# Expert feed-forward of a mixture-of-experts step: one wait per weight unit for both halves of the weights, and the slot product issued behind the next weight split

## What was changed

On PE the wait for the high half at the head of a unit and the wait for the low half after eight of its twelve matmuls become one wait for the low half at the head (the low half is made from the high one, so the high one is there too). The twelve matmuls run in another order within the unit, row block by row block. On DVE the two `slots_y` calls of an expert move from ahead of the low half of unit j+3 to the end of step j. Counts and shapes of all instructions but the waits stay.

```diff
-                pe.wait_ge(ex_hi, e * EU + (j + 1))
+                pe.wait_ge(ex_lo, e * EU + (j + 1))
                 n = unit_of(j, following)
                 h = n // 8 if n < 16 else 2 + (n - 16) // 4
                 kts = KT if h < 2 else FT
-                k0 = 2 * (n % 8 if h < 2 else n % 4)
-                xh, xl = (xhi, xlo) if h < 2 else (hthi, htlo)
                 for b in range(2):
-                    k = k0 + b
-                    for left in (xh, xl):
+                    k = 2 * (n % 8 if h < 2 else n % 4) + b
+                    hi, lo = (xhi[:, k, :], xlo[:, k, :]) if h < 2 else (hthi[:, k, :], htlo[:, k, :])
+                    for left, ring in ((hi, ehi), (hi, elo), (lo, ehi)):
                         for c in range(2):
                             w = 1024 * b + 512 * c
-                            nc.tensor.matmul(pu[0:SLOTS, 2 * (h % 2) + c, :], left[:, k, :], ehi[:, j % AHEAD, w:w + 512],
-                                             start=k == 0 and left is xh, stop=False)
-                pe.wait_ge(ex_lo, e * EU + (j + 1))
-                for b in range(2):
-                    k = k0 + b
-                    for c in range(2):
-                        w = 1024 * b + 512 * c
-                        last = nc.tensor.matmul(pu[0:SLOTS, 2 * (h % 2) + c, :], xh[:, k, :], elo[:, j % AHEAD, w:w + 512],
-                                                start=False, stop=k == kts - 1)
+                            last = nc.tensor.matmul(pu[0:SLOTS, 2 * (h % 2) + c, :], left, ring[:, j % AHEAD, w:w + 512],
+                                                    start=k == 0 and left is hi and ring is ehi,
+                                                    stop=k == kts - 1 and left is lo)
                 last.then_inc(ex_mm, 1)
...
@@ vector_program, expert(e, following), for j in range(EU)
                 if j == (18 if following else 16):
                     turned_lo(htlo[:, 4:8, :], hthi[:, 4:8, :], TURNS * e + 5, 1)
-                if j in ((21, 23) if following else (19, 23)):
-                    slots_y(e, int(j == 23), j + 1)
                 if following or j + AHEAD < EU:
                     unit_lo(e, j + AHEAD)
                 if j == 10:
                     turned_lo(htlo[:, 0:4, :], hthi[:, 0:4, :], TURNS * e + 4, 0)
...
                     turned_lo(xlo[:, 4 * g:4 * g + 4, :], xhi[:, 4 * g:4 * g + 4, :], TURNS * e + (6 + g), g % 2)
                 if not following and j == 12:
                     one_hot()
+                if j in ((21, 23) if following else (19, 23)):
+                    slots_y(e, int(j == 23), j + 1)
```

## The computation

```python
gate, idx = lax.top_k(aff.T, cap)
xe = xt[idx]
hid = jax.nn.silu(jnp.einsum('ecd,edf->ecf', xe, w_g)) * jnp.einsum('ecd,edf->ecf', xe, w_u)
ye = jnp.einsum('ecf,efd->ecd', hid, w_d) * gate[..., None].astype(xe.dtype)
out = jnp.zeros_like(xt).at[idx.reshape(-1)].add(ye.reshape(-1, D_MODEL))
```

## The kernel as it stood

| | |
|---|---|
| time, median of 3 runs | 3080.68 us (3080.47 to 3080.94) |
| time of the profiled execution | 3080.94 us |
| its span in the profile | 3079.2 us |
| PE busy | 2965.9 us, 96% |
| PE weight load busy | 2509.8 us, 82% |
| DVE busy | 2168.0 us, 70% |
| ACT busy | 1418.1 us, 46% |
| chain of waits that ended last | PE 86%, DVE 5%, DMA 5% |
| matmuls on `ehi` (L1143) and `elo` (L1150), share of that chain | 23% and 12% |

### Profiler output for the unedited kernel

How to read it: one execution, slowest core, us unless ns; L and a number is a source line. 1 busy time by engine, 2 the same in 40 slices (tenths; PEclk the granted TensorE clock), 3 DMA queues, 4 the chain that set the end, 5 groups by cost and what they waited for, 6 DMA issues and landing times.

```text
span 3079.2 us, 50658 instructions
## 1 busy us (share of the span) xinstructions
PE 2965.9 (96%) x20078; PEld 2509.8 (82%) x20078; DVE 2168.0 (70%) x2407; ACT 1418.1 (46%) x1627; POOL 325.7 (11%) x448
## 2 busy tenths in 40 slices
PE   5999999999999999999999998799999999999997
PEld 4899999989999999989999997466666666666665
DVE  5778876566666666674244334899999999999997
ACT  3223333333333333333122222477777777777775
POOL 0011210111101111110011111000100000001000
PEclk9999999999999999999999999899999999999998
DMA  9544433554545444453345434899999999999995
GB/s 402 228 145 130 138 121 100 186 191 170 203 165 196 179 184 180 176 189 120 116 175 181 134 120 164 316 375 398 385 376 389 393 393 393 392 390 379 378 402 175
DMA packets 131269, 756.45 MB, mean 246 GB/s; under 512 B 17552, under 2 KB 27840, under 8 KB 56656
## 3 DMA queue, kind: packets, MB, share of 16 engines
q1 hardware_dynamic: 98832, 636.54, 53.8%
q0 software_dynamic: 32272, 117.53, 12.2%
HBM read 686.87 MB, written 60.58 MB: 243 GB/s over the span
## 4 chain that ended last, share of the span: by engine, by line
PE 86%; DVE 5%; DMA 5%; ACT 1%; issue 1%; POOL 0%; DVEq 0%; SPq 0%; POOLq 0%; ACTq 0%
PE pu L1143 23%; PE pu L1150 12%; PE pu L770 10%; PE pu L771 10%; PE pu L772 10%; PE pu L852 3%; PE pu L854 3%; PE pu L855 3%; PE pt L749 2%; PE pt L952 2%; DMA raw<-in_w_ada 2%; PE ps L855 1%; PE ps L854 1%; PE ps L852 1%; PE ps L930 1%
## 5 line engine op out<-in xcount | busy, mean ns | idle before, releaser
L2309 DVE TENSOR_TENSOR elo<-ering,ehi 128x2048 fp32r<-128x2048 f32 x384 | 871.8, 2287 | 93.2 <-ACT ehi L1544 89.3
L1544 ACT CAST ehi<-ering 128x2048 fp32r<-128x2048 f32 x384 | 731.3, 1912 | 242.2 <-PE pu L1150 242.0
L770 PE MATMUL pu<-hhi,whi 128*128 128x320 f32 x2144 | 679.7, 317 | 7.1 <-DVE hlo L2060 5.6
L772 PE MATMUL pu<-hhi,wlo 128*128 128x320 f32 x2144 | 663.3, 309 | 0.0
L771 PE MATMUL pu<-hlo,whi 128*128 128x320 f32 x2144 | 663.1, 309 | 0.0
L770 PEld LDWEIGHTS pu<-hhi,whi 128*128 128x128 f32 x2144 | 403.7, 188 | 16.4 <-issue 9.9
L771 PEld LDWEIGHTS pu<-hlo,whi 128*128 128x128 f32 x2144 | 403.9, 188 | 1.6
L772 PEld LDWEIGHTS pu<-hhi,wlo 128*128 128x128 f32 x2144 | 403.3, 188 | 0.0
L1143 PE MATMUL pu<-ehi,xhi 128*80 128x512 f32 x1024 | 320.7, 394 | 0.0
L1143 PE MATMUL pu<-ehi,xlo 128*80 128x512 f32 x1024 | 319.7, 393 | 0.0
L1150 PE MATMUL pu<-elo,xhi 128*80 128x512 f32 x1024 | 277.4, 392 | 0.0
(11 more groups left out here) (382 smaller groups left out, 4536.9 us busy)
## 6 DMA issues: line engine op xcount, KB each, us to landing
ering<-in_w_experts SPq DMA_DIRECT2D x384, 1024.0 KB, 9.3
raw<-in_w_ada SPq DMA_DIRECT2D x96, 1024.0 KB, 7.7
blocks<-in_w_in SPq DMA_DIRECT2D x72, 512.0 KB, 3.9
raw<-in_w_in SPq DMA_DIRECT2D x34, 1024.0 KB, 5.0
raw<-in_w_attn_out SPq DMA_DIRECT2D x16, 1024.0 KB, 5.7
raw<-in_w_out SPq DMA_DIRECT2D x16, 1024.0 KB, 4.9
gates_tanh<-th POOLq DMA_DIRECT2D x32, 320.0 KB, 2.4
gl<-gates_tanh POOLq DMA_DIRECT2D x32, 320.0 KB, 3.5
```

The costliest lines, as they stand in the source:

```text
L770: nc.tensor.matmul(o, whi[:, dk, w:w + 128], hi[:, kt, cols], start=kt == 0, stop=False)
L772: last = nc.tensor.matmul(o, wlo[:, dk, w:w + 128], hi[:, kt, cols], start=False, stop=kt == kts - 1)
L1544: nc.scalar.copy(ehi[:, j % AHEAD, :], ering[:, slot, :]).then_inc(ex_hi, 1)
L2309: nc.vector.tensor_tensor(elo[:, j % AHEAD, :], ering[:, slot, :], ehi[:, j % AHEAD, :].bitcast(F32), ALU.subtract).then_inc(ex_lo, 1)
```

## On the chip

Slower: a run takes 0.57% more time than it did.

The kernel after takes 3098.08 us (median of 4 runs, 3097.16 to 3099.49) against 3080.57 us before: a ratio of 1.0057 with a 95% interval of 1.0039 to 1.0075, so 12 to 23 us slower. The profiled execution took 3094.01 us. Run again beside a newer set of runs of the kernel before, the kernel after was slower by a ratio of 1.0048 (1.0034 to 1.0062).

The account below looks back on a forecast made before the run. The prediction took TensorE to set the pace, with nothing to gain. It added 5.7 us for the moved slot product and about 0.6 us for tight places, 6.3 us in sum, giving 3087.0 us, between 3082.0 and 3092.0.

Parts of the forecast that it names:

- nothing to gain: In the expert loop TensorE is busy for all 68.00 us, so the change has no time to remove.
- the slot product: At the next expert's unit 0, the moved product delays TensorE's first weight load by 0.38 us an expert, 5.7 us.
- where the low half is latest: Unit 18, 0.17 us left: moved wait costs at most 0.1 us, nothing elsewhere; about 0.6 us for tight places.
- light ones: Units 0 to 6 of an expert, in which DVE was said to catch up; no size of their own.

## Review

### Why the prediction was wrong: a late low half in unit 3 that the head wait uncovered

The change cost 17.5 us when first measured (3098.08 against 3080.57 us, ratio 1.0057, interval 1.0039 to 1.0075) and 14.2 us when the kernel was run again. The forecast was 3087.0 us, a slowdown of 6.3 us, and a range up to 3092.0. The direction was right; the size was not.

In what follows a unit is one of the 24 portions of an expert's weights, numbered 0 to 23, with twelve matmuls each; its head is its first matmul. The period is the distance between the heads of unit 0 of successive experts. High and low half are the two parts into which ACT and DVE split a unit's weights.

**The main cause.** Two stalls of TensorE, about equally dear, once in each of the 15 experts that another follows, lengthen the expert loop from 68.09 to 68.98 us. At unit 3 the single wait at the head makes TensorE stand until the low half is done, which a table load of 1.28 us on ACT makes late. At unit 0 TensorE needs the slot product of the expert before, which DVE now computes only after the unit's low half and a turned low half. With only the two waits of a unit made into one, the kernel took 3086.21 us against 3081.19 us (ratio 1.0016, interval 1.0007 to 1.0025; period +0.41 us, all at unit 3). With only the slot products moved behind the next low half, it took 3086.98 us (ratio 1.0019, 1.0010 to 1.0028; period +0.43 us, all at unit 0). With only the order of the matmuls changed the difference was not resolved (ratio 1.0004, 0.9995 to 1.0013; period +0.09 us). The three periods add up to 0.93 us where the whole change costs 0.89 us.

**Right: nothing to gain.** The forecast said that TensorE, busy in all of a 68.00 us stretch at the full clock, left nothing for fewer waits or another order to remove. No kernel with a part of the change was faster than before.

**Right: the slot product.** The forecast put it on the path at the head of the next expert's unit 0: the low half of that unit, a turned low half and the product run one after the other, so PE starts 0.38 us later. The distance from head 23 to head 0 grew by 0.37 us with this move alone (2.77 to 3.14 us). That the two agree so closely is in part luck: the forecast moved the weight load from 2291.27 to 2291.65, 0.06 us behind the end of the product, and took that for the delay of the unit, while in the kernel after the load came 0.22 us behind the product's end (2294.99 to 2295.21) and the matmul right with it. The term was also a little short: unit 0 itself then took 2.83 us instead of 2.76. In the kernel after, the first weight load of the unit stands at 2295.21 and its matmul at 2295.22, where in an unbroken stream the load runs some 0.22 us ahead, under the matmul before; that the restart is what lengthens the unit is my reading of these rows and was not tested. Together this is 0.43 us an expert, 6.5 us over 15 experts by the period and 5.8 us in time (3.1 to 8.6), against 5.7 us forecast.

**Wrong: where the low half is latest.** The forecast searched for the tightest place for the wait at the head and took unit 18, with 0.17 us left, allowing 0.1 us an expert there and nothing elsewhere. The step that failed is this term of the sum, about 0.6 us in all: with the single wait alone it measured 0.41 us an expert, 6.1 us over 15 experts by the period and 5.0 us in time, all of it at unit 3. Unit 18 did not stall. It was not even the tightest of the units that are on time: in the kernel before, the low half of unit 2 ended at 2296.73 us, 0.06 us before its weight load at 2296.79; it did not stall either. The place that counted was unit 3, where the low half was already late in the kernel before: it ended at 2300.05 us, 0.49 us after the unit's first weight load at 2299.56. It could not be seen as a wait, because PE had eight matmuls of the high half to run first and asked for the low half at 2301.40. The forecast took units 0 to 6 for light ones, in which DVE catches up; but the 1.03 us that DVE stood idle there, ahead of the low half that starts at 2297.76, was no room: DVE was waiting for a late high half.

**What makes it late.** In each turn of the loop ACT runs a table load of 1.28 us between its wait for PE and its cast for unit 3. Expert 15, which stands behind the loop and has no such load, has its low half of unit 3 at 2979.79 us, 0.63 us ahead of the weight load at 2980.42, in the kernel before. With one 128 x 1 copy put at the head of ACT's expert, ahead of that wait, the load falls into idle time. In the kernel with the single wait alone this brought the period from 68.49 back to the 68.09 us of before and the time to 3081.50 us against 3081.99 us, a ratio of 0.9997 (0.9988 to 1.0006). In the whole change it took the period from 68.98 to 68.59 us and the time to 3089.01 us; what stays is the slot product and the small cost of the order. So the wait at the head costs only what the table load makes it cost. The Trainium skill, "ScalarE activation tables: per-element evaluation and per-set limits", section "Table sets in the compiler and the runtime", says that the back end places table loads block by block. The trace agrees in this case: the load at the loop's head comes back in every expert, ahead of a plain cast, though the casts behind the second load (the one ahead of the silu) need none.

**How far the numbers close.** With the term for unit 3 set right (15 x 0.41 = 6.1 us instead of 0.6) the forecast's sum would have been 3092.5 us; beyond that the forecast missed the 0.05 us an expert by which the slot product's term was short and the 0.09 us for the order of the matmuls, to which it gave no cost. The period of the loop explains 15 x 0.89 = 13.3 us, which is close to the growth of the profiled span (13.1 us) and to the 14.2 us of the second measurement. The first measurement, 17.5 us, has an interval of 12 to 23 us that holds both. Its profiled execution took 3094.01 us, the four others 3097.16 to 3099.49 us, so some 3 to 5 us of them stand in no trace, and what they are stays open.

### What to carry to other kernels

A wait that never shows as a wait may still be hiding late data. Before moving it earlier, compare when the data is ready with the new place of the wait for every step of a loop, above all the steps behind a special instruction such as a table load, and not only for the steps where the producer looks busiest. When an engine has a one-off job in each turn of a loop, place it ahead of the wait it would otherwise follow; and issue the short work that releases the bottleneck engine ahead of long work that is not needed yet.

### What the runs showed of the hardware

A table load took 1.28 us, and the instruction behind it started at once. In the kernel before, the load at 2294.52 ends at 2295.80 and the cast starts at 2295.81. With the early copy added to the kernel after, the load at 2295.40 ends at 2296.68 and the copy starts at 2296.70. The Trainium skill, "ScalarE: Activation LUTs", section "What ACT_TABLE_LOAD costs", gives about 1283 ns for the load and about 1380 ns more for a drain. The first figure agrees with this trace; of the second nothing is seen here, as the load at 2295.40 follows a cast that ended at 2295.38 and the next instruction follows the load by 0.02 us. For this loop the price of a switch is 1.28 us.

The order of the matmuls, with the high half of the tokens as the stationary operand of four matmuls in a row instead of two, brought no gain: a plain unit of twelve matmuls took 2.77 us instead of 2.76 us, with as many weight loads as before.
